# Shifted bias tables written table by table, and index rows fetched in nine transfers behind the fifth projected piece

**Profile.** The page is one execution under the profiler, slowest core; times in us unless marked ns, Lnnn a source line. Parts: engine busy times, 40 slices in busy tenths (PEclk is TensorE's granted clock), DMA queues, the critical chain, the costliest instruction groups (busy, mean ns, idle before and its releaser), DMA issues.

```text
span 2161.1 us, 23390 instructions
## 1 busy us (share of the span) xinstructions
PE 1772.5 (82%) x7771; PEld 1242.7 (58%) x7772; DVE 1102.0 (51%) x2189; ACT 642.7 (30%) x1467; POOL 295.4 (14%) x276
## 2 busy tenths in 40 slices
PE   2857698988898877678599999999993799999950
PEld 2546567676676655556488888886441444444420
DVE  5429987988888857843522333331545211111137
ACT  1214333333433335445212121210112222322322
POOL 0010022232322300144000000000000100100025
PEclk9978799999999978799799999999996799999985
DMA  8181455668668532311212121211220587765434
GB/s 286 66 265 55 106 164 138 176 152 204 150 154 185 151 95 71 81 40 50 61 49 69 49 69 49 69 37 43 72 85 10 177 267 245 247 219 194 146 117 155
DMA packets 258873, 271.11 MB, mean 125 GB/s; under 512 B 63000, under 2 KB 214352, under 8 KB 258224
## 3 DMA queue, kind: packets, MB, share of 16 engines
q1 hardware_dynamic: 240032, 215.30, 35.5%
q0 software_dynamic: 7648, 33.36, 4.7%
q10 hardware_dynamic: 11096, 21.20, 2.7%
HBM read 261.03 MB, written 63.57 MB: 150 GB/s over the span
## 4 chain that ended last, share of the span: by engine, by line
PE 56%; DVE 18%; DMA 11%; issue 6%; ACT 4%; POOL 3%; SPq 2%; POOLq 0%; ACTq 0%; DVEq 0%
PE pb L1204 8%; PE psS L1100 5%; PE psS L1101 5%; PE psS L1102 5%; PE psS L1155 5%; DMA oT<-in_w_exp_up 4%; PE psS L1221 4%; PE pb L899 3%; DMA PT<-in_w_ada 3%; DVE SR L1771 3%; DVE isel L1730 3%; DVE top L1729 2%; PE pb L900 2%; PE pb L901 2%; PE psT L1044 2%
## 5 line engine op out<-in xcount | busy, mean ns | idle before, releaser
L1204 PE MATMUL pb<-oT,attn 128*128 x496 | 227.9, 614 | 15.7 <-DMA oT<-in_w_exp_up 15.6
L1312 ACT ACTIVATE SR<-SR,negm 128x128 f32<-128x128 f32 (+4 forms) x224 | 133.5, 596 | 275.4 <-DVE negm L1775 270.9
L1100 PE MATMUL psS<-uhi_r,ring_r 128*128 128x512 f32 x512 | 200.3, 391 | 5.4 <-DVE ring_r L1873 5.4
L1102 PE MATMUL psS<-uhi_r,ring_r 128*128 128x512 f32 x512 | 200.0, 391 | 0.0
L1101 PE MATMUL psS<-uT_r,ring_r 128*128 128x512 f32 x512 | 200.0, 391 | 0.0
L899 PE MATMUL pb<-uhi_r,ring_r 128*128 128x512 f32 x384 | 179.7, 468 | 10.2 <-DVE ring_r L1674 10.2
L1729 DVE MAX8 top<-isel 128x8 f32<-128x384 f32 (+5 forms) x192 | 170.5, 888 | 2.5
L1204 PEld LDWEIGHTS pb<-oT,attn 128*128 128x128 f32 x496 | 95.1, 197 | 127.8 <-issue 127.8
L1730 DVE MATCH_REPLACE8 isel<-top,isel 128x384 f32<-128x384 f32 (+5 forms) x192 | 168.2, 876 | 0.0
L900 PE MATMUL pb<-uT_r,ring_r 128*128 128x512 f32 x384 | 159.0, 414 | 0.0
L901 PE MATMUL pb<-uhi_r,ring_r 128*128 128x512 f32 x384 | 158.6, 413 | 0.0
(11 more groups left out here) (292 smaller groups left out, 3381.9 us busy)
## 6 DMA issues: line engine op xcount, KB each, us to landing
ring<-in_w_in SPq DMA_DIRECT2D x63, 512.0 KB, 4.0
oT<-in_w_exp_gate SPq DMA_DIRECT2D x31, 1024.0 KB
oT<-in_w_exp_up SPq DMA_DIRECT2D x31, 1024.0 KB
isel<-in_w_exp_down SPq DMA_DIRECT2D x31, 1024.0 KB
PT<-in_w_ada SPq DMA_DIRECT2D x32, 512.0 KB, 5.0
block_results<-attn ACTq DMA_DIRECT2D x31, 512.0 KB, 2.9
attn_r<-qk_leading SPq DMA_DIRECT2D x50, 256.0 KB, 5.1
attn_r<-qk_remaining SPq DMA_DIRECT2D x50, 256.0 KB, 5.7
```

Source lines behind the costliest of these rows:

```text
L1100: mm(o, whi, hi, start=(k == 0), stop=False)
L1102: last = mm(o, wlo, hi, start=False, stop=(k == KT - 1))
L1204: last = mm(pb[r][:], XT[:, r, k * P:(k + 1) * P], expert_w[:, slot, k * HALF:(k + 1) * HALF], start=(k == 0), stop=(k == KT - 1))
```

**Starting point.**

| what | value |
|---|---|
| time, median of 3 | 2160.31 us (2158.82 to 2160.57) |
| the profiled execution: its time, its span | 2163.41 us, 2161.1 us |
| TensorE matmul busy | 1772.5 us (82%) |
| VectorE busy | 1102.0 us (51%) |
| ScalarE busy | 642.7 us (30%) |
| GpSimd busy | 295.4 us (14%) |
| granted TensorE clock, mean | 0.911 |

**Reference program.**

```python
def rel_bias(rel_table, dist, h0, nh):
    return rel_table[:, h0:h0 + nh].astype(jnp.float32)[t5_bucket(jnp.maximum(dist, 0))]

# D, for each block of 128 queries:
rel = jax.nn.relu(jnp.einsum('bqhd,bsd->bqhs', iq_blk, ik))           # 8 heads of 32
index_score = jnp.einsum('bqhs,bqh->bqs', rel, iw_blk)
index_score = jnp.where(kpos <= qpos, index_score, -jnp.inf)
_, sel = lax.top_k(index_score, k_sel)                                # 256 of up to 1024
s = einsum(q_blk, gather(k, sel)) * scale + bias                      # softmax, values
```

**Change tried.** The tables are put in the order in which they are used, and `shifted` holds one block for each table and head. GpSimd writes these 24 blocks one after the other: B, C0, C1 and C2 when index scores 1, 13, 25 and 37 are made, A and D between the units 22 to 34 and 54 to 66. Each write waits for the one before it. The strip of a table's first head waits for that table's four writes, where one wait for all tables stood before. SyncE reads the index queries in nine transfers (three of 512 KB, six of 256 KB) in place of 24 of 128 KB, and issues them behind the writes of piece 4, once pieces 2 and 3 are written; the three reads of the keys stay behind piece 5.

```diff
--- before.py
+++ after.py
@@ -38,8 +38,8 @@
     COL[_n] = sum(w for _, w in SPLITS[:len(COL)])
 
 
-TABLES = (("A", 0, 1024, 1023, 1, 1023), ("B", 4, 256, 255, 1, 127), ("C0", 8, 256, 255, 1, 128),
-          ("C1", 12, 256, 255, 4, 128), ("C2", 16, 128, 127, 8, 127), ("D", 20, 1024, 1023, 1, 1023))
+TABLES = (("B", 4, 256, 255, 1, 127), ("C0", 8, 256, 255, 1, 128), ("C1", 12, 256, 255, 4, 128),
+          ("C2", 16, 128, 127, 8, 127), ("A", 0, 1024, 1023, 1, 1023), ("D", 20, 1024, 1023, 1, 1023))
 TAB_OFF, _o = {}, 0
 for _t in TABLES:
     TAB_OFF[_t[0]] = _o
@@ -270,6 +270,13 @@
 def head_waits_for(H):
 
     return last_piece_of({"B": "B", "A": "A", "D": "Dq"}.get(UNITS[8 * H][0], UNITS[8 * H][0]))
+
+
+SHIFT_AT, TABLE_OUT, _o = {}, {}, 0
+for _i, _t in enumerate(TABLES):
+    SHIFT_AT[_t[0]] = _o
+    _o += P * (_t[2] + P + 1)
+    TABLE_OUT[_t[0]] = 16 + 64 * (_i + 1)
 
 
 def head_loads(H):
@@ -648,8 +655,10 @@
             def strip_load(H):
                 name, h, _, _, _ = UNITS[8 * H]
                 width = {x[0]: x[2] for x in TABLES}[name]
-                c0 = TAB_OFF[name] + P - 1
-                src = scratch["shifted"][h, 0:P * (TAB_W + P)].rearrange("(p n) -> p n", p=P)[:, c0:c0 + width]
+                if h == 0:
+                    sp.wait_ge(tab_out, TABLE_OUT[name])
+                src = scratch["shifted"][h, SHIFT_AT[name]:SHIFT_AT[name] + P * (width + P)
+                                         ].rearrange("(p n) -> p n", p=P)[:, P - 1:P - 1 + width]
                 sp.dma_start(strip_of(H)[:, 0:width], src).then_inc(head_in[H % 2], 16)
 
             def score_loads(H):
@@ -718,16 +727,20 @@
                 for w in loads_after(n):
                     weight_load(w)
                 piece_out(n)
+                if n == 4:
+                    wait_staged(3)
+                    for h0, h1, rows3 in ((0, 4, oT_r[:, 0:2, :, :].rearrange("p a b s -> p (a b) s")), (4, 6, oT_r[:, 2, :, :]),
+                                          (6, 8, attn_r[:, 5:7, :])):
+                        r0, r1 = T_ROW["iq"] + 32 * h0, T_ROW["iq"] + 32 * h1
+                        for i, buf in enumerate(("qk_hi", "qk_hi", "qk_lo")):
+                            sp.dma_start(rows3[32 * i:32 * i + 32, :, :].bitcast(F32),
+                                         scratch[buf][r0:r1, :].rearrange("(h p) n -> p h n", p=32)
+                                         ).then_inc(idx_in[h0 >= 4], 16)
                 if n == N_FIRST - 1:
                     wait_staged(N_FIRST - 1)
                     for i, buf in enumerate(("qk_hi", "qk_lo", "qk_hi")):
                         sp.dma_start(ik_stack[32 * i:32 * i + 32, :].bitcast(F32), scratch[buf][T_ROW["ix"]:T_ROW["ix"] + 32, :]
-                                     ).then_inc(idx_in[0], 16)
-                    for h in range(8):
-                        r0 = T_ROW["iq"] + 32 * h
-                        for i, buf in enumerate(("qk_hi", "qk_hi", "qk_lo")):
-                            sp.dma_start(iq_stack[h][32 * i:32 * i + 32, :].bitcast(F32), scratch[buf][r0:r0 + 32, :]
-                                         ).then_inc(idx_in[(h + 1) // 3], 16)
+                                     ).then_inc(idx_in[2], 16)
 
             for b in range(N_IDX):
                 if b:
@@ -737,7 +750,6 @@
                     for w in loads_after(n):
                         weight_load(w)
                 if b == 45:
-                    sp.wait_ge(tab_out, 80)
                     head(0)
             sp.wait_ge(scores_ready, N_IDX)
             head(1)
@@ -977,8 +989,11 @@
                 j, h = 2 + s // 8, s % 8
                 if s >= 2:
                     pe.wait_ge(relu_taken, s - 1)
-                if j == 2 and h in (0, 2, 5):
-                    pe.wait_ge(idx_in[(h + 1) // 3], 144)
+                if s == 0:
+                    pe.wait_ge(idx_in[2], 48)
+                    pe.wait_ge(idx_in[0], 48)
+                if s == 4:
+                    pe.wait_ge(idx_in[1], 96)
                 for c in range(0, (j + 1) * P, HALF):
                     wd = min(HALF, (j + 1) * P - c)
                     last = mm(psS[s % 2][:, c:c + wd], iq_stack[h][:, j * P:(j + 1) * P], ik_stack[:, c:c + wd],
@@ -1530,11 +1545,26 @@
             pool.wait_ge(tab_taken, N_TAB)
             pool.dma_start(scratch["gtab"], isel[0:4, 0:TAB_W]).then_inc(tab_out, 16)
             pool.wait_ge(tab_out, 16)
-            for h in range(4):
-                pool.dma_start(scratch["shifted"][h, 0:P * (TAB_W + P + 1)].rearrange("(p n) -> p n", p=P)[:, 0:TAB_W],
-                               scratch["gtab"][h:h + 1, :].broadcast_to([P, TAB_W])).then_inc(tab_out, 16)
+
+            def shift_table(name, h):
+
+                i = [x[0] for x in TABLES].index(name)
+                pool.wait_ge(tab_out, 16 * (1 + 4 * i + h))
+                wd, at = TABLES[i][2] + P, SHIFT_AT[name]
+                pool.dma_start(scratch["shifted"][h, at:at + P * (wd + 1)].rearrange("(p n) -> p n", p=P)[:, 0:wd],
+                               scratch["gtab"][h:h + 1, TAB_OFF[name]:TAB_OFF[name] + wd].broadcast_to([P, wd])
+                               ).then_inc(tab_out, 16)
+
             pool.wait_ge(cond_ready, 1)
+            for i, name in enumerate(("B", "C0", "C1", "C2")):
+                pool.wait_ge(scores_ready, 12 * i + 1)
+                for h in range(4):
+                    shift_table(name, h)
             for g in range(A0):
+                if g in (22, 26, 30, 34):
+                    shift_table("A", (g - 22) // 4)
+                if g in (54, 58, 62, 66):
+                    shift_table("D", (g - 54) // 4)
                 if g in ADA_BLOCK:
                     cond_piece(ADA_BLOCK[g])
                 if g in NORM_B_BLOCK:
```

**After the run.** Run time went down by 0.68%.

| what | before | after |
|---|---|---|
| time, median (range) | 2160.44 us (2158.82 to 2161.11) | 2144.94 us (2140.16 to 2146.95) |
| ratio to before, 95% interval | | 0.9932 (0.9914 to 0.9951) |
| the profiled execution: time, span | 2163.41, 2161.1 us | 2146.95, 2145.0 us |
| TensorE, VectorE busy | 1772.5, 1102.0 us | 1772.4, 1103.6 us |
| GpSimd busy, instructions | 295.4 us, 276 | 306.5 us, 296 |

What follows compares the result with a forecast made beforehand. The prediction took TensorE's wait for index rows, then VectorE's index sums and top-k, as the path. About 19 us of wait plus 3 of clock made 22, against 0 to 5 for contention: 2138 us, between 2130 and 2149.

Steps and rivals of the forecast that it cites:

- The wait ahead of the first index score is what the change shortens, and it lies on the path: TensorE's 21.94 us wait for index rows until 144.83; VectorE, busy 41.09 of 43 us from 200, moves forward whole.
- Two to three microseconds of the wait stay, about 19 go: TensorE ends its pieces near 122.9, last reads land about 125: 2 to 3 of 21.94 us stay.
- 8 to 10 us for the 3.1 MB of index rows: Index rows asked for behind piece four at about 107, in by 118, at the table writes' 7.4 MB in 19.3 us.
- landed at 120: Piece five's write, handed on at 113.77 behind the rows, lands at about 120; its three small reads at about 125.
- Asking for the rows earlier is part of the gain: Index rows requested behind piece four at about 107 are in by 118; assumed within the 19 us, no separate size.
- Three microseconds of clock come back: TensorE ran at 0.50 from 145 to 150; some 8 us at half clock cost about 4 us, counted as 3.
- Contention of the 24 table writes, 0 to 5 us: 24 smaller writes beside the index scores and heads, where the transfer share was 0.20, cost 0 to 5 us.
- The other side, no gain because piece 5 queues behind the rows: Rows in no sooner, 24 table writes delay staged pieces and VectorE by half a microsecond each: about 2170 us; slower 0.04.
- the sum of 22: Total gain ahead of the index scores: about 19 us of TensorE's wait plus 3 us of clock, 22 us.

**Why the prediction was right, and which term was too large.**

The main cause of the 15.5 us (2160.44 to 2144.94 us, ratio 0.9932, 0.9914 to 0.9951) is that the 7.4 MB of table writes no longer run while piece 5 is written and the index rows are read. Before, these writes ran from 113.4 until about 143 us; from 126 to 141, while the index rows were being asked for, they moved 4.47 MB and SyncE's queue 0.70 MB. With the tables moved alone and the rows read as before, the kernel took 2137.29 and 2139.69 us in two sets of runs (ratios 0.9898 and 0.9927), within the noise as much as the whole change; with the early rows alone it took 2162.80 us (1.0024, 1.0005 to 1.0043).

- *The wait ahead of the first index score is what the change shortens, and it lies on the path.* Right. TensorE waited 21.94 us before and 8.59 us after. The lead, 14.4 us at the first score (1.1 of them already there at piece 4), was 16.7 us when VectorE had made the last index sum and 16.1 us at the end of the profiled executions. In between it went down to 12.3 us at the start of the gate projections and to 10.6 at their end, and 3.8 us came back in the next stage, where the kernel before ran at a granted clock of 0.98 against 1.00 and waited 2.03 us more for a transfer. That the end agrees so well with the last index sum is luck in part: from that sum to the gate projections the kernel before needed 799.5 us, the changed one 803.9 in this profile and 799.2 in a second one, where the loss did not come back.
- *Two to three microseconds of the wait stay, about 19 go.* This is the term that was mis-sized: 8.6 us stayed, and 13.35 went. I had put 8 to 10 us for the 3.1 MB of index rows, at a rate of 384 GB/s: 7.4 MB of tables in 19.3 us. That rate was misread, since 19.3 us is the median of four writes that landed 10.6 to 27.8 us after they were asked for; from 126 to 141 us they moved 298 GB/s. The index rows took some 18 us, from 106.0 to about 124 (the last asked for at 110.7, 13.5 us to landing), in a queue that moved some 210 to 240 GB/s with a weight load of 512 KB and piece 5 among them. Piece 5's write, asked for at 112.30 behind them in the same queue, did not let the key rows be asked for before 126.92, where I had it landed at 120. With half of the rows asked for behind the keys, the key rows were asked for at 120.17, and the first score came at 123.5 us in place of 130.4. The Trainium skill, DMA: Bandwidth & Descriptors, section Queues, rings and completion order, says that each DMA engine takes the descriptors of one ring in their order; the traces agree: the same write was done 14.6 us after it was asked for behind 3.1 MB of index rows, and 3.4 us after with none of them ahead of it (the tables moved alone).
- *Asking for the rows earlier is part of the gain.* This was a silent step of the sum, and it was wrong. With the tables moved alone the first score came at 123.8 us, 6.6 us sooner than with the early request, since it needs only the keys and two heads, nine small reads, and those were no longer behind the other heads' rows. At the last index sum about 4 us of this were left; in the whole time the difference, 2.1 us on one chip, is not told from zero. With the tables left in place, the early request made the wait longer, 33.52 us in place of 21.94.
- *Three microseconds of clock come back.* Right in size: from the first score to the first top-k step the kernel needs 14.3 us in place of 17.8, at a mean granted clock of 0.88 in place of 0.75; 1.3 of the 3.5 us are a second wait for rows that is gone. The shorter gap does not explain it: with the early rows alone, after a gap of 33.5 us, the clock was back at 1.00 some 4 us after the first score, against some 9 before and 3.5 after the whole change. Of these three, only the kernel before had a second wait for rows, of 1.3 us, in that stretch; whether that wait kept the clock low stays open.
- *Contention of the 24 table writes, 0 to 5 us.* Within the range, but of another kind: the stretch of index sums became 1.2 us longer, because GpSimd's first conditioning piece stands behind the writes and now runs beside VectorE's sums, two of which took 1.85 and 1.59 us in place of 1.15. Spreading the tables is not needed for the gain: with the four old writes held back until the first score, and nothing spread, the kernel took 2139.09 us (0.9918, 0.9888 to 0.9948).
- *The other side, no gain because piece 5 queues behind the rows.* The queue was real: 13.35 us of the wait went where about 19 were forecast, most of what the sum of 22 was too high by. It was not long enough to eat the gain.

**What to carry to other kernels.**

Ahead of a wait, count which transfers the waiting engine needs first, and move what is not needed out of their way; here moving 7.4 MB of writes behind the first index score brought, within the noise, the whole gain. Asking earlier for bulk data in the same queue as a small transfer that gates the start pushes that transfer back: ask early for no more than the first steps use, and for the rest behind the small one. Size such a queue by the rate that this very kind of transfer shows in the trace, and take a rate from bytes over the time from the first request to the last landing: a median time to landing is that of one of several transfers, not of all of them.

**What the runs showed of the hardware.**

- SyncE's queue, reading index rows of 4 KB into 32 partitions at a time with a weight load of 512 KB among them, moved some 210 to 240 GB/s with the DMA share at 1.00. The broadcast table writes moved 4.47 MB, 298 GB/s, from 126 to 141 us, while SyncE's queue, with index rows waiting in it, moved 0.70 MB.
- Behind 3.1 MB of index rows and a weight load of 512 KB in SyncE's queue the issue of one 256 KB write took 5.36 us; with only the weight load ahead of it, it took 0.32. So the queue held up its issuer too.
- A VectorE sum of two operands in on-chip memory took 1.85 us in place of 1.15, and with the tables written in four pieces 2.93 us in place of 0.62, while GpSimd ran its own products and sums. The Trainium skill, SBUF — State Buffer, section SBUF: two separate sides, says that a GpSimd operation that reads SBUF and a VectorE operation with two inputs from SBUF exclude each other from a shared pair of ports for a whole instruction. These durations fit that: the sum of 1.85 us ended 0.96 us after the GpSimd operation that was running when it began, and GpSimd's next one took 2.00 us, where the kernel before had it done in 1.29.
- TensorE's granted clock fell from 1.00 to 0.50 (1.2 of 2.4 GHz) in the gap ahead of the first index score, whether that was 8.6, 21.9 or 33.5 us, and was still at 0.50 when work began again. So shortening the gap from 21.9 to 8.6 us did not spare the fall; with the tables moved alone, where the waits for rows were 0.9 and 2.7 us, the clock was at 0.50 from 130 to 132 us as well.
